# First input product: shift rows by TensorE, three tiles in step with h, weights fetched sooner

## Chip, core and metric

One core of a Trainium2 chip (trn2). The metric is the device time of one execution in microseconds (us), median of the runs of each kernel. PE is TensorE, DVE VectorE, ACT ScalarE, SP the engine whose queue issues all transfers here.

## What is computed

The whole program is four transformer layers with adaptive modulation. The change concerns its first step: a modulation row from the condition vector `c`, `h = x * (1 + sc1) + sh1`, and the first product `h @ w_in`.

```python
    c_act = jax.nn.silu(c)
    for l in range(DEPTH):
        mod = c_act @ ada_w[l] + ada_b[l]
        sh1, sc1, g1, sh2, sc2, g2 = [m[:, None, :] for m in jnp.split(mod, 6, axis=-1)]
        h = x * (1.0 + sc1) + sh1
        if l % 2 == 0:
            e = l // 2
            y = _even_mixer(h, ab_w_in[e], ab_w_out[e], lower_bounds[e], hgrn_norm_g[e],
                            attn_sinks[e], cos, sin)
...
def _even_mixer(h, w_in, w_out, lb, norm_g, sinks, cos, sin):
    z = h @ w_in
```

Here `x` has 512 tokens and 1024 features, `w_in` is 1024 x 2816 (22 tiles of 128 outputs). Everything is f32.

## The kernel before

Features lie on the 128 partitions, tokens along the free dimension, so `h` is eight k tiles `f` of 128 x 512. A product tile `g` sums over the eight k tiles. Each operand is split into a high and a low f32r part (`w_hi`, `w_lo`; `h_hi`, `h_lo`), and a product takes three passes per k tile: 24 matmuls of 128x512 a tile.

For each weight tile SP fetches `w_raw` (`sp_fetch`, 512 KB, two buffers, so tile g waits for `w_lo` of g - 2), ACT copies it to `w_hi` (`act_split`, which waits for product g - 2), DVE subtracts to get `w_lo` (`dve_split`), and PE multiplies (`pe_product`). Each engine's program is written out by hand in program order, and engines meet only at semaphores.

**Start.** `h` needs two modulation values per feature, the scale and the shift. One "job" is the row block of 128 features of `ada_w` (512 KB, features on partitions) times silu(c), which DVE does with a multiply and reduce (`dve_job`, L482). The list START has 16 jobs: scale f (number 2f) and shift f (number 2f + 1) for f = 0 to 7. `sp_start` issues for each f both jobs' rows and `x` of f; the weights of tile 0 come behind f = 2, those of tile 1 behind f = 3. For each f, ACT makes `h` (L533) and `h_hi` (L535), DVE `h_lo` (L570, `dve_low`). The splits of tiles 0 and 1 stand at f = 4 and 5. PE runs products 0 and 1 as a pair (`pe_pair`), tile 1 three k tiles behind.

**The input stage** (`sp_in1`, `act_in1`, `dve_in1`, `pe_in1`). Iteration n of DVE first splits tile n + 1, then does elementwise work of the gates, tables and chunk levels, and then the jobs of the list IN1 (24 more rows, for layer 0) that `IN1_SLOTS[n]` puts there. Their rows go to a ring of two buffers in `spare`. In SP's iteration n stands first the fetch of weight tile n + 3 (it waits for `w_lo` of tile n + 1), and then the fetches of IN1 rows j + 2 for the jobs j of slot n (each waits for job j). From tile 10 on PE has scores of the recurrence between the products.

## Time and profile before

| | |
|---|---|
| median of 3 runs | 2655.66 us (2654.42 to 2659.95) |
| profiled execution, its own time | 2648.78 us |
| its span | 2647.5 us |
| mean granted TensorE clock | 0.985 |
| PE busy | 2534.3 us, 96% of the span |
| DVE busy | 1725.3 us, 65% |
| ACT busy | 1056.3 us, 40% |
| first product matmul starts | 27.89 us |

Times inside a trace count from the start of the span. A busy share is a mean over stages with different limits; the stages that the change touches are the first 130 us.

### The profile page before, as it was taken

The page shows a single profiled execution, that of the slowest core. Times are in us where ns is not written, and L with a number is a line of the kernel's source. Part 1 is how long each engine was busy: PE and PEld are TensorE (multiplying, and loading weights), DVE is VectorE, ACT ScalarE, POOL GpSimd, SP SyncE. Part 2 cuts the span into 40 slices and gives each one's busy share as a digit, 9 for nine tenths or more (in the row PEclk, how much of TensorE's full clock was granted, in tenths as well). Part 3 has the DMA queues.
Part 4 walks back from the last instruction along what each step waited for, and adds up shares of the span by engine and source line. Part 5 has one row for each costly group of instructions (what it writes and reads, how often), then busy time and mean ns, then how long its engine had stood idle before and what let it go on. Part 6 is the DMA issues. An engine that isn't in the chain of part 4 may idle for free.

```text
span 2647.5 us, 31959 instructions
## 1 busy us (share of the span) xinstructions
PE 2534.3 (96%) x13016; PEld 2112.1 (80%) x13016; DVE 1725.3 (65%) x2369; ACT 1056.3 (40%) x1454; POOL 24.2 (1%) x31
## 2 busy tenths in 40 slices
PE   4998999999999999999989999999999999999998
PEld 3787788888778888778768888888888787788887
DVE  7886798887698778767534655235534686663553
ACT  3547442233454244443343433123324564442342
POOL 0000000000100000000000000000000000000000
PEclk9999999999999999999999999999999999999999
DMA  8432288654146666211101112112211111223222
GB/s 303 168 104 80 95 290 296 218 187 143 53 143 198 200 199 214 88 63 41 62 9 64 49 64 71 65 56 64 73 63 56 56 49 40 80 96 103 96 97 87
DMA packets 90369, 296.67 MB, mean 112 GB/s; under 512 B 9056, under 2 KB 22880, under 8 KB 89968
## 3 DMA queue, kind: packets, MB, share of 16 engines
q1 hardware_dynamic: 90224, 294.64, 33.5%
q8 instruction: 103, 1.69, 0.3%
q14 instruction: 42, 0.34, 0.0%
HBM read 289.88 MB, written 2.10 MB: 110 GB/s over the span
## 4 chain that ended last, share of the span: by engine, by line
PE 84%; DVE 9%; ACT 3%; issue 2%; DMA 1%; SPq 0%; DVEq 0%; ACTq 0%
PE ps L351 71%; PE ps L379 3%; PE ps L888 1%; PE ps L3124 1%; PE ps L3092 1%; DVE gatt L917 1%; DMA spare<-in_ada_w 1%; DVE w_lo L330 1%; PE ps L2470 1%; PE ps L3105 1%; DVE h_lo L570 1%; DMA m_start<-in_ada_w 1%; ACT w_hi L322 0%; DVE x L1697 0%; DVE gcomb L2867 0%
## 5 line engine op out<-in xcount | busy, mean ns | idle before, releaser
L351 PE MATMUL ps<-h_hi,w_hi 128*128 128x512 f32 (+1 forms) x2400 | 806.9, 372 | 13.8 <-DVE w_lo L330 12.4
L351 PE MATMUL ps<-h_lo,w_hi 128*128 128x512 f32 (+1 forms) x2400 | 796.7, 367 | 0.0
L351 PE MATMUL ps<-h_hi,w_lo 128*128 128x512 f32 (+1 forms) x2400 | 796.6, 367 | 0.0
L330 DVE TENSOR_TENSOR w_lo<-w_raw,w_hi 128x1024 fp32r<-128x1024 f32 (+2 forms) x319 | 414.0, 1298 | 428.6 <-ACT w_hi L322 427.6
L322 ACT ACTIVATE w_hi<-w_raw 128x1024 fp32r<-128x1024 f32 (+2 forms) x319 | 356.2, 1117 | 747.0 <-PE ps L351 715.2
L351 PEld LDWEIGHTS ps<-h_hi,w_hi 128*128 128x128 f32 x2400 | 451.1, 189 | 99.5 <-DVE w_lo L330 18.9
L351 PEld LDWEIGHTS ps<-h_hi,w_lo 128*128 128x128 f32 x2400 | 452.9, 189 | 76.0
L351 PEld LDWEIGHTS ps<-h_lo,w_hi 128*128 128x128 f32 x2400 | 453.2, 189 | 74.7 <-issue 1.4
L351 PE MATMUL ps<-g_hi,w_hi 128*128 128x512 f32 (+1 forms) x880 | 295.7, 369 | 0.8 <-DVE w_lo L330 0.8
L351 PE MATMUL ps<-g_lo,w_hi 128*128 128x512 f32 (+1 forms) x880 | 294.8, 368 | 0.0
L351 PE MATMUL ps<-g_hi,w_lo 128*128 128x512 f32 (+1 forms) x880 | 294.8, 368 | 0.0
L400 DVE SCALAR_TENSOR_TENSOR x<-ps,mods,x 128x512 f32<-128x512 f32 (+1 forms) x112 | 75.3, 690 | 194.7 <-PE ps L351 185.3
L482 DVE CUSTOM_DVE_ANT_0 m_raw<-m_raw,c_act,small 128x1024 f32<-128x1024 f32 x155 | 196.1, 1280 | 4.4 <-DMA m_raw<-in_ada_w 4.3
L351 PEld LDWEIGHTS ps<-g_hi,w_hi 128*128 128x128 f32 x880 | 165.3, 188 | 29.6 <-DVE w_lo L330 1.4
L351 PEld LDWEIGHTS ps<-g_lo,w_hi 128*128 128x128 f32 x880 | 165.3, 188 | 28.0 <-issue 0.5
L351 PEld LDWEIGHTS ps<-g_hi,w_lo 128*128 128x128 f32 x880 | 165.3, 188 | 28.0
L1785 ACT ACTIVATE g_hi<-gated 128x512 fp32r<-128x512 f32 (+1 forms) x88 | 60.4, 686 | 226.9 <-DVE gated L1844 226.9
L1831 DVE SCALAR_TENSOR_TENSOR conv_u<-ps,small,conv_u 128x510 f32<-128x510 f32 (+2 forms) x220 | 148.6, 692 | 3.1
L1780 ACT ACTIVATE silu_u<-conv_u 128x512 f32<-128x512 f32 (+1 forms) x88 | 60.4, 687 | 202.9 <-DVE conv_u L1831 202.9
L379 PE MATMUL ps<-h_hi,w_hi 128*128 128x512 f32 (+1 forms) x176 | 71.6, 422 | 46.8 <-DVE w_lo L330 27.9
L1846 DVE TENSOR_TENSOR g_lo<-gated,g_hi 128x512 fp32r<-128x512 f32 (+1 forms) x88 | 66.8, 759 | 66.2 <-ACT g_hi L1785 66.2
L1831 DVE SCALAR_TENSOR_TENSOR conv_v<-ps,small,conv_v 128x511 f32<-128x511 f32 (+1 forms) x132 | 82.9, 656 | 13.5 <-ACT conv_v L1773 11.9
(442 smaller groups left out, 2580.4 us busy)
## 6 DMA issues: line engine op xcount, KB each, us to landing
w_raw<-in_up SPq DMA_DIRECT2D x176, 512.0 KB, 3.5
m_raw<-in_w_mod SPq DMA_DIRECT2D x96, 512.0 KB, 3.5
w_raw<-in_down SPq DMA_DIRECT2D x64, 704.0 KB, 4.1
m_raw<-in_ada_w SPq DMA_DIRECT2D x59, 512.0 KB, 4.8
w_raw<-in_in SPq DMA_DIRECT2D x39, 512.0 KB, 3.5
...
```

Of the source, the lines that this page charges most:

```text
L322: act.activation(k.w_hi[s][:, 0:w], k.w_raw[s][:, 0:w], ACT.Copy).then_inc(*k.tick("w_hi", g))
L330: dve.tensor_tensor(k.w_lo[s][:, 0:w], k.w_raw[s][:, 0:w], k.w_hi[s][:, 0:w].bitcast(F32), ALU.subtract).then_inc(*k.tick("w_lo", g))
L351: last = pe.matmul(k.ps[:, product_bank(g, bank) if place is None else place, 0:tn], a[:, c, :], b[:, c, t0:t0 + tn], start=c == 0 and n = ...
L379: last = pe.matmul(k.ps[:, product_bank(t, bank), 0:tn], a, b[:, c, t0:t0 + tn], start=c == 0 and n == 0, stop=c == KD - 1 and n == 2)
L400: last = dve.scalar_tensor_tensor(x, k.ps[:, product_bank(g, bank), 0:tn], gates[bank], x, ALU.mult, ALU.add)
L482: dve.tensor_tensor_reduce(w, w, vector, 1.0, bias, ALU.mult, ALU.add, column(last)).then_inc(*k.tick("mods", job.key))
L570: k.nc.vector.tensor_tensor(k.h_lo[:, f, ts], value, k.h_hi[:, f, ts].bitcast(F32), ALU.subtract).then_inc(*k.tick("h_lo", key))
L888: last = pe.matmul(out, unit_of(lhs, rows, cols), right, start=True, stop=True)
L1780: act.activation(f["silu"][:, :], f["conv"][0][:, :], ACT.Silu).then_inc(*k.tick("silu", g))
L1785: act.activation(f["hi"][:, j, :], f["g"][:, :], ACT.Copy).then_inc(*k.tick("g_hi", (block, layer, half, j)))
L1831: last = dve.scalar_tensor_tensor(o, k.ps[:, product_bank(g, bank), lo - d:hi - d], w, o, ALU.mult, ALU.add)
L1846: dve.tensor_tensor(f["lo"][:, j, :], f["g"][:, :], f["hi"][:, j, :].bitcast(F32), ALU.subtract).then_inc(*k.tick("g_lo", key))
```

## The change

- Six of the eight shift rows (`SHIFTS`: f = 0 to 4 and 7) are no longer DVE jobs. Their weights come in another layout (`ada_first`, same 512 KB), and PE sums them with eight 128x1 matmuls in full f32 (`pe_shift`); DVE adds the bias (`dve_shift`).
- `pe_pair` is replaced by `START_ORDER`: tiles 0, 1 and 2 are worked k tile by k tile with the six sums between. A one-element entry is a shift sum, an entry (g, c) is k tile c of tile g. Tile 2 has weights in free columns beside `h_hi` and PSUM bank 5.
- On SP weights 0, 1 and 2 come behind f = 0, 1 and 2, and weight 3 behind f = 7. The iterations of the input stage now fetch weight n + 4. The constants in `small` come in two pieces, and the first two IN1 rows are issued in `sp_start`.
- Within each f, DVE now makes `h_lo` of f at once, except for f = 5 and 6, whose order is written out.
- ACT scales each `x` by alpha right after its `h_hi`, where before all eight came at the end.
- `IN1_SLOTS` puts 1, 1, 1, 1 jobs into iterations 0 to 3 (before 3, 3, 0, 1) and one more in each of 15 to 18 (0, 0, 1, 0 to 1, 1, 2, 1); 20 has one fewer. Slots 4 to 14 have the same counts in both.
- Far behind, at the attention, the first key's turn waits for both keys' swaps, and the first query's swap also waits for the second key's sum.

```diff
 def product_bank(g, bank):
+    if g == THIRD:
+        return THIRD_BANK
     return (1, 3, 0, 2)[g % 4] if in_four(g) else 2 * (g % 2) + bank
...
+        beside_high = self.h_hi[:, :, 0:CTX]
+        self.w_third = [beside_high[:, :, i * P:(i + 1) * P] for i in range(2)]
+        self.c_cols = self.coef[:, 0, 0, :]
...
+def weights(k, g):
+
+    if g == THIRD:
+        return k.w_third
+    return [w[g % 2][:, 0:ORDER[g][2] * P].rearrange("p (k n) -> p k n", n=P) for w in (k.w_hi, k.w_lo)]
+
+
+def buffer_before(g):
+    return None if g <= THIRD else {THIRD + 1: 1, THIRD + 2: 0}.get(g, g - 2)
...
+SHIFTS = (0, 1, 2, 3, 4, 7)
...
-IN1_SLOTS = _spread(IN1, [3.0, 3.0, 0.5, 0.5, 2.0, 2.0, 2.0, 1.0, 2.0, 0.0] + [0.45] * 7 + [0.3, 0.4, 1.6, 1.6, 0.0])
+IN1_SLOTS = _spread(IN1, [1, 1, 1, 1, 2, 2, 2, 1, 2, 0, 1, 0, 1, 0, 1, 1, 1, 2, 1, 2, 1, 0])
...
+FIRST_COLS = 192
+
+
 def sp_start(k):
+
     sp, ins = k.nc.sync, k.ins
+    sp.dma_start(k.c_cols, ins["c_cols"]).then_inc(*k.tick("small", "c", 16))
+    sp.dma_start(k.small[:, 0:FIRST_COLS], ins["small"][:, 0:FIRST_COLS]).then_inc(*k.tick("small", "first", 16))
     sp.dma_start(k.c_act[:, 0, :], ins["c_rows"][:, 0:D].to_broadcast([P, D])).then_inc(*k.tick("c_load", "first", 16))
-    sp.dma_start(k.small[:, :], ins["small"]).then_inc(*k.tick("small", None, 16))
     for f in range(KD):
         sp_job_fetch(k, START, 2 * f)
-        sp_job_fetch(k, START, 2 * f + 1)
+        if f in SHIFTS:
+            sp.dma_start(k.m_start[2 * f + 1], ins["ada_first"][f, :, :]).then_inc(*k.tick(f"shift_load{f}", None, 16))
+        else:
+            sp_job_fetch(k, START, 2 * f + 1)
         sp.dma_start(k.x[:, f, LATS], ins["x"][:, f, :]).then_inc(*k.tick(f"x_load{f}", None, 16))
-        if f in (2, 3):
-            sp_fetch(k, f - 2)
+        if f <= THIRD:
+            sp_fetch(k, f)
+    sp_fetch(k, 3)
+    sp.dma_start(k.small[:, FIRST_COLS:], ins["small"][:, FIRST_COLS:]).then_inc(*k.tick("consts", "small", 16))
+    for n in range(IN1_RING):
+        sp_job_fetch(k, IN1, n)
     sp.dma_start(k.mean[:, :].bitcast(I32), ins["positions"].to_broadcast([P, LAT])).then_inc(*k.tick("consts", "positions", 16))
     sp.dma_start(k.ident[:, :], ins["ident"]).then_inc(*k.tick("consts", None, 16))
-    sp_fetch(k, 2)
...
 def act_start(k):
+
     act = k.nc.scalar
+    act.wait_ge(*k.seen("small", "first"))
+    act.activation(k.c_cols, k.c_cols, ACT.Silu).then_inc(*k.tick("c_cols"))
     act.wait_ge(*k.seen("c_load", "first"))
     act.activation(k.c_act[:, 0, :], k.c_act[:, 0, :], ACT.Silu).then_inc(*k.tick("c_act", "first"))
+    act_split(k, 0)
     for f in range(KD):
-        h = k.tmp[f % 2][:, :]
-        if f in (4, 5):
-            act_split(k, f - 4)
+        h, x = k.tmp[f % 2][:, :], k.x[:, f, LATS]
         act.wait_ge(*k.seen(f"x_load{f}"))
+        act.wait_ge(*k.seen("mods", START[2 * f].key))
         act.wait_ge(*k.seen("mods", START[2 * f + 1].key))
         if f >= 2:
             act.wait_ge(*k.seen("h_lo", ("first", f - 2)))
-        act.activation(h, k.x[:, f, LATS], ACT.Identity, scale=k.mod(0, 0, 1, f), bias=k.mod(0, 0, 0, f)).then_inc(*k.tick("first_value", f))
+        act.activation(h, x, ACT.Identity, scale=k.mod(0, 0, 1, f), bias=k.mod(0, 0, 0, f)).then_inc(*k.tick("first_value", f))
         act.wait_ge(*k.seen("first_value", f))
         act.activation(k.h_hi[:, f, LATS], h, ACT.Copy).then_inc(*k.tick("h_hi", ("first", f)))
-    for f in range(KD):
-        x = k.x[:, f, LATS]
+        if f in (1, 2):
+            act_split(k, f)
         act.activation(x, x, ACT.Copy, scale=ALPHA).then_inc(*k.tick("x_scaled", ("first", f)))
...
+def shift_sum(k, f):
+    return k.ps[:, 2 * (f % 4), f:f + 1]
+
+
+def pe_shift(k, f):
+
+    pe = k.nc.tensor
+    pe.wait_ge(*k.seen("c_cols"))
+    pe.wait_ge(*k.seen(f"shift_load{f}"))
+    if f >= 4:
+        pe.wait_ge(*k.seen("mods", START[2 * (f - 4) + 1].key))
+    w = k.m_start[2 * f + 1].rearrange("p (k n) -> p k n", n=P)
+    for c in range(KD):
+        last = pe.matmul(shift_sum(k, f), w[:, c, :], k.c_cols[:, c:c + 1], start=c == 0, stop=c == KD - 1)
+    last.then_inc(*k.tick("shift_summed", f))
+
+
+def dve_shift(k, f):
+    dve = k.nc.vector
+    dve.wait_ge(*k.seen("shift_summed", f))
+    dve.tensor_tensor(k.mod(0, 0, 0, f), shift_sum(k, f), k.col("ada_b", f), ALU.add).then_inc(*k.tick("mods", START[2 * f + 1].key))
...
     for f in range(KD):
         dve_job(k, START, 2 * f)
-        dve_job(k, START, 2 * f + 1)
-        if f:
-            dve_low(k, "first", f - 1, LATS, k.tmp[(f - 1) % 2][:, :])
-        if f in (4, 5):
-            dve_split(k, f - 4)
-    dve_low(k, "first", KD - 1, LATS, k.tmp[(KD - 1) % 2][:, :])
+        if f == 6:
+            low(5)
+        if f in SHIFTS:
+            dve_shift(k, f)
+        else:
+            dve_job(k, START, 2 * f + 1)
+        if f == 0:
+            dve_split(k, 0)
+        if f == 7:
+            low(6)
+        if f not in (5, 6):
+            low(f)
+        if f in (1, 2):
+            dve_split(k, f)
...
+START_ORDER = [(0,), (0, 0), (1,), (0, 1), (1, 0), (2,), (1, 1), (0, 2), (3,), (1, 2), (2, 0), (4,), (2, 1), (0, 3), (1, 3), (2, 2),
+               (0, 4), (1, 4), (2, 3), (0, 5), (1, 5), (2, 4), (7,), (0, 6), (1, 6), (2, 5), (1, 7), (0, 7), (2, 6), (2, 7)]
...
 def sp_in1(k):
     sp, g0 = k.nc.sync, BASE["in1"]
-    for n in range(IN1_RING):
-        sp_job_fetch(k, IN1, n)
     for n in range(22):
-        sp_fetch(k, g0 + n + 3)
+        if n < 21:
+            sp_fetch(k, g0 + n + 4)
...
-    pe_pair(k, g0, LAT, k.h_hi, k.h_lo, [("h_lo", ("first", c)) for c in range(KD)])
-    for n in range(2, 22):
+    pe_start(k)
+    for n in range(3, 22):
...
     for n in range(22):
-        if n:
+        if n in (1, 2):
+            dve_split(k, g0 + n + 2)
+        if n >= 4:
             dve_split(k, g0 + n + 1)
...
-    if p:
-        sp.wait_ge(*k.seen("roped", ("q", p - 1, "sum")))
+    sp.wait_ge(*k.seen("roped", ("q", p - 1, "sum") if p else ("k", 1, "sum")))
...
-    dve.wait_ge(*(k.seen("swap", (key[1], 1)) if key[0] == "q" else k.seen(f"swap_key{key[1]}", 1)))
+    dve.wait_ge(*(k.seen("swap", (key[1], 1)) if key[0] == "q" else k.seen("swap", ("key", 1, 1))))
```

What stands on each engine now. On SP in the input stage, before (`w_raw` rows are weight tiles, here tiles 5 to 9; `spare` rows are IN1 rows; a wait on `mods` is for the job two earlier):

```order
L312 DMA w_raw_56<-in_in 128x1024 [waits w_lo]
L312 DMA w_raw_55<-in_in 128x1024 [waits w_lo]
L464 DMA spare<-in_ada_w 128x4x256 [waits mods]
L312 DMA w_raw_56<-in_in 128x1024 [waits w_lo]
L464 DMA spare<-in_ada_w 128x4x256 [waits mods] x2
L312 DMA w_raw_55<-in_in 128x1024 [waits w_lo]
L464 DMA spare<-in_ada_w 128x4x256 [waits mods] x2
L597 DMA mean<-in_reset 128x512 [waits load,tables]
L598 DMA rstd<-in_rot 128x384
L312 DMA w_raw_56<-in_in 128x1024 [waits w_lo]
L464 DMA spare<-in_ada_w 128x4x256 [waits mods] x2
```

and now, the same weight tiles:

```order
L320 DMA w_raw_56<-in_in 128x1024 [waits w_lo]
L486 DMA spare<-in_ada_w 128x4x256 [waits mods]
L320 DMA w_raw_55<-in_in 128x1024 [waits w_lo]
L486 DMA spare<-in_ada_w 128x4x256 [waits mods]
L320 DMA w_raw_56<-in_in 128x1024 [waits w_lo]
L486 DMA spare<-in_ada_w 128x4x256 [waits mods]
L320 DMA w_raw_55<-in_in 128x1024 [waits w_lo]
L486 DMA spare<-in_ada_w 128x4x256 [waits mods] x2
L320 DMA w_raw_56<-in_in 128x1024 [waits w_lo]
L486 DMA spare<-in_ada_w 128x4x256 [waits mods] x2
```

Before, the IN1 rows that slot 4 frees stand behind the fetch of tile 7, which waits for the split of tile 5; now they stand behind the fetch of tile 8, which waits for the split of tile 6.

On DVE in the input stage now, the jobs of slot 5, the split of tile 7, the jobs of slot 6 and the split of tile 8 (rows with `spare` are jobs and wait for their transfer, `mods` rows read their sum, `w_lo` rows are splits):

```order
L504 ISA spare,mods_63<-spare,c_act,small 128x4x256 [waits job_load0]
L504 ISA mods_63 128x1
L504 ISA spare,mods_63<-spare,c_act,small 128x4x256 [waits job_load1]
L504 ISA mods_63 128x1
L353 TENSOR_TENSOR w_lo_60<-w_raw_56,w_hi_58 128x1024 [waits w_hi]
L504 ISA spare,mods_63<-spare,c_act,small 128x4x256 [waits job_load0]
L504 ISA mods_63 128x1
L504 ISA spare,mods_63<-spare,c_act,small 128x4x256 [waits job_load1]
L504 ISA mods_63 128x1
L353 TENSOR_TENSOR w_lo_59<-w_raw_55,w_hi_57 128x1024 [waits w_hi]
```

Between these splits stand the same number of jobs as before; they are IN1 rows 6 to 9 where they were rows 9 to 12. The rows 8 and 9 stand right behind the split on which the SP row ahead of their fetch waits.

On PE at the start now behind the sum of f = 0 (`ps<-coef` are shift sums, with `coef` holding silu(c) as columns; `w_hi_57` is tile 0, `w_hi_58` tile 1):

```order
L372 MATMUL ps<-h_hi,w_hi_57 128x512 [waits h_lo,w_lo]
L372 MATMUL ps<-h_lo,w_hi_57 128x512
L372 MATMUL ps<-h_hi,w_lo_59 128x512
L590 MATMUL ps<-coef,m_start_82 128x1 [waits shift_load1,c_cols]
L590 MATMUL ps<-coef,m_start_82 128x1 x7
L372 MATMUL ps<-h_hi,w_hi_57 128x512 [waits h_lo]
L372 MATMUL ps<-h_lo,w_hi_57 128x512
L372 MATMUL ps<-h_hi,w_lo_59 128x512
L372 MATMUL ps<-h_hi,w_hi_58 128x512 [waits h_lo,w_lo]
L372 MATMUL ps<-h_lo,w_hi_58 128x512
L372 MATMUL ps<-h_hi,w_lo_60 128x512
L590 MATMUL ps<-coef,m_start_84 128x1 [waits shift_load2,c_cols]
```

Before, the first rows were k tiles 0 to 3 of product 0 with nothing else between. Now the sum of f = 1 stands behind k tile 0 of product 0, which waits for `h_lo` of f = 0, and the sum of f = 2 behind k tile 0 of product 1, which waits for the split of tile 1.

## Rows read from the trace of the kernel before

**Rows 1.** The page, part 4: shares of the chain that ended last, by engine.
```profile
PE 84%; DVE 9%; ACT 3%; issue 2%; DMA 1%; SPq 0%; DVEq 0%; ACTq 0%
```

**Rows 2.** Waits of PE up to 220 us: total us, times, longest.
```profile
PE ps L351 <- DVE w_lo L330: 10.0, 6, 4.3
```

**Rows 3.** Timeline to 40 us, DVE and ACT: start us, us, instruction, [idle before].
```profile
8.00 1.28 DVE L482 CUSTOM_DVE_ANT_0 m_start<-m_start,c_act,small 128x1024 f32<-128x1024 f32 x1 [1.18 <-DMA m_start<-in_ada_w]
...
23.46 1.28 DVE L482 CUSTOM_DVE_ANT_0 m_start<-m_start,c_act,small 128x1024 f32<-128x1024 f32 x1 [1.34 <-DMA m_start<-in_ada_w]
...
37.45 0.81 ACT L533 ACTIVATE tmp<-x,mods 128x512 f32<-128x512 f32 x1 [1.53 <-DVE mods L482]
...
38.29 0.63 ACT L535 ACTIVATE h_hi<-tmp 128x512 fp32r<-128x512 f32 x1
...
38.96 0.69 DVE L570 TENSOR_TENSOR h_lo<-tmp,h_hi 128x512 fp32r<-128x512 f32 x1 [0.99 <-ACT h_hi L535]
```

**Rows 4.** Timeline to 40 us, PE: neighbouring matmuls early and later.
```profile
29.31 0.63 PE L379 MATMUL ps<-h_hi,w_hi 128*128 128x512 f32 x1
...
29.73 0.63 PE L379 MATMUL ps<-h_lo,w_hi 128*128 128x512 f32 x1
...
35.46 0.39 PE L379 MATMUL ps<-h_hi,w_hi 128*128 128x512 f32 x1
...
35.69 0.39 PE L379 MATMUL ps<-h_lo,w_hi 128*128 128x512 f32 x1
```

**Rows 5.** Timeline, PE: two bursts of full-f32 matmuls.
```profile
2065.66 1.05 PE L3073 MATMUL ps<-ones,tmp 128*128 128x1 f32 x8 [0.69 <-ACT tmp L3228]
...
245.84 3.35 PE L1267 MATMUL ps<-ident,z 128*128 128x128 f32 x16 [4.37 <-DVE z L1430]
```

**Rows 6.** Timeline, PE: the first matmul after idle time.
```profile
47.71 0.79 PE L351 MATMUL ps<-h_hi,w_hi 128*128 128x512 f32 x1 [4.29 <-DVE w_lo L330]
...
94.41 0.50 PE L351 MATMUL ps<-h_hi,w_hi 128*128 128x512 f32 x1 [2.17 <-DVE w_lo L330]
```

**Rows 7.** Windows: busy of PE, PEld, DVE, ACT, POOL; granted clock; DMA; GB/s.
```profile
95.00:97.50 2.50, 2.50 (x8) 1.91 (x7) 0.64 (x3) 1.68 (x2) 0.00 (x0) 0.52 1.00 354
...
735.00:737.50 2.50, 2.40 (x6) 1.18 (x5) 2.50 (x6) 2.10 (x3) 0.00 (x0) 0.50 0.18 74
```

**Rows 8.** Timeline, DVE: its waits for IN1 rows between 40 and 56 us.
```profile
44.90 1.42 DVE L482 CUSTOM_DVE_ANT_0 spare<-spare,c_act,small 128x1024 f32<-128x1024 f32 x1 [2.63 <-DMA spare<-in_ada_w]
...
50.37 1.28 DVE L482 CUSTOM_DVE_ANT_0 spare<-spare,c_act,small 128x1024 f32<-128x1024 f32 x1 [1.51 <-DMA spare<-in_ada_w]
...
54.06 1.28 DVE L482 CUSTOM_DVE_ANT_0 spare<-spare,c_act,small 128x1024 f32<-128x1024 f32 x1 [2.40 <-DMA spare<-in_ada_w]
```

**Rows 9.** Timeline, DVE: split of tile 5, a gate part behind it, split of tile 10.
```profile
67.54 1.22 DVE L330 TENSOR_TENSOR w_lo<-w_raw,w_hi 128x1024 fp32r<-128x1024 f32 x1
...
68.75 1.22 DVE L1105 TENSOR_SCALAR z<-z 128x2048 f32<-128x2048 f32 x1
...
98.64 1.22 DVE L330 TENSOR_TENSOR w_lo<-w_raw,w_hi 128x1024 fp32r<-128x1024 f32 x1
```

**Rows 10.** Waits from 60 to 200 us: total us, times, longest.
```profile
DVE spare L482 <- DMA spare<-in_ada_w: 6.4, 6, 2.0
...
DVE w_lo L330 <- ACT w_hi L322: 6.2, 6, 2.5
```

**Rows 11.** Chain of waits, 40 to 130 us: transfers of IN1 rows on it.
```profile
67.65 3.88 DMA spare<-in_ada_w
...
72.88 5.66 DMA spare<-in_ada_w
```

**Rows 12.** Timeline at 125 us: split of tile 13, and PE's last work before product 13.
```profile
125.95 1.22 DVE L330 TENSOR_TENSOR w_lo<-w_raw,w_hi 128x1024 fp32r<-128x1024 f32 x1
...
126.93 1.02 PE L1226 MATMUL ps<-z,rstd 128*128 128x512 f32 x2
```

**Rows 13.** Timeline, DVE, at the key turns of the attention.
```profile
2051.39 0.75 DVE L3384 SCALAR_TENSOR_TENSOR k_raw<-k_raw,small,acos 128x512 f32<-128x512 f32 x1 [5.95 <-ACT tmp L3188]
```

More of the change, by code:

```diff
@@ L342, in pe_product @@
             pe.wait_ge(*k.seen(*key))
[L343 to L344 removed]
+    wh, wl = weights(k, g)
     for c in part:
```

48 lines of the change are left out of this document (30 added, 18 removed).

## Prediction

> **What bounds the kernel now.** I read the page first: PE is busy 96% of the span (table) and holds 84% of the chain that ended last [rows 1], so a local change is worth only the time at which PE waits. The waits of PE up to 220 us put 10.0 us, in six pieces, on the low weight parts behind tile 1 [rows 2], beside the first start at 27.9 us of the table. The timeline then shows where two of them stand: 4.29 us at 47.7 us (tile 2) and 2.17 us at 94.4 us (tile 9) [rows 6]. Last I read DVE beside them. Product 9 begins when DVE's split is done, and near 127 us DVE ends the split of tile 13 at 127.2 while PE's work ahead of product 13 ends at about 127.4 [rows 12]. The reader is to see that two engines are level there: whatever makes DVE late at tile 10 makes PE late at tile 13, undiminished. So the sum follows DVE from the end of the last `h_lo`, T, to the split of tile 5, to that of tile 10. Before, T is 38.96 + 0.69 = 39.65 us [rows 3].
>
> **The start: T.** Two paces compete. *Transfers.* DVE waited for START row 0 until 8.00 and for row 8 until 23.46 us [rows 3]. Between the two lie eight rows (4.19 MB), four pieces of `x` (1.05 MB) and two weight tiles (1.05 MB): 6.29 MB in 15.46 us, 407 GB/s. At that rate the last shift row of the change, with one weight tile more (+1.3 us) and 0.34 MB of constants fewer (-0.8 us) ahead of it, lands near 34.9 us. With its sum and the path to `h_lo` (below) the transfers alone would allow T = 39.4.
>
> *The loop.* A shift sum ends, DVE adds the bias (about 0.2 us, estimate), ACT makes `h` and `h_hi`, DVE `h_lo`: 37.45 to 38.29 to 38.96 to 39.65, so 2.2 us [rows 3], together with the add and the semaphores about 2.5. The matmuls of a k tile are three times 0.23 us at 2.4 GHz or 0.42 us at 1.2 GHz [rows 4]: 0.7 or 1.3 us. A sum is eight full-f32 matmuls with one column; no row has eight. Four of them (eight records) took 1.05 us, and sixteen records at the low clock 3.35 us [rows 5]: 1.9 and 3.3 us, the bounds. The first sum, from 8.5 us, has a cold engine, so `h_lo` of f = 0 is ready near 14.4. From there the order of PE closes a loop: the sum of f = 1 stands behind k tile 0 of product 0, that of f = 2 behind the split of tile 1 (1.4) and k tile 0 of product 1, that of f = 3 behind k tile 2 of product 0. At the high clock the next three `h_lo` come at 14.4 + 0.7 + 1.9 + 2.5 = 19.5, then 19.5 + 1.4 + 0.7 + 1.9 + 2.5 = 26.0, then 31.1; at the low clock at 21.5, 30.0, 37.1. For f = 4 DVE's own order rules (a job of 1.2 us, then 2.5): 34.8 or 40.8. Two jobs and the same path follow for f = 5: 39.4 or 45.4.
>
> Here PE has run out of ready k tiles for some 2.5 us. After 2.17 us without work [rows 6] the granted clock read 0.52, almost all at 1.2 GHz, from 95.0 to 97.5 us, and near 735 us, where short waits stood between k tiles, it read 0.50 with PE busy 2.40 of 2.50 us [rows 7]. So three k tiles (3.9) and the sum of f = 7 (3.3) follow slowly, and 2.5 more: T = 49.1 with a fast first half, 55.1 with a slow one. If the clock stayed high throughout, DVE's two last jobs and two turns of ACT would set T = 45. I take T = 50, near the middle of 45 to 55, because rows 5 leave the sum's price open by 1.4 us and it stands four times in the loop. **Term 1: 50.0 - 39.65 = +10.4 us** (bounds +5.4 and +15.4). The six jobs that DVE no longer does cost it nothing and earn nothing here, since they are replaced by waiting for PE and ACT.
>
> **From T to the split of tile 5.** Before it took from 39.65 to 67.54 + 1.14 = 68.7 us [rows 3, 9], 29.0 us. Three jobs move out (3 x 1.2), the split of tile 2 is already done (1.2), and the waits for IN1 rows of 2.63, 1.51 and 2.40 us [rows 8] go, as these rows are issued ahead and only one job stands at a time: -11.3. Against it, the split of tile 3 waits for product 1 and ACT, about 0.6 more than the job beside it covers. **Term 2: -10.7 us.** This is the change's real gain, and it contains PE's 4.29 us wait.
>
> **From the split of tile 5 to that of tile 10.** In the SP rows of the change the fetch of weights n + 4 now stands ahead of slot n's IN1 rows. Both the old and the new weight fetch wait for the split two tiles earlier, so the weights come no sooner, but the rows behind them wait one split longer. In DVE's rows, 8 and 9 are wanted right behind the very split that lets SP go on. So a transfer that was hidden in part is now open. A row took 3.88 us from issue to landing alone and 5.66 beside a weight tile [rows 11]; as the weight is issued first and takes 1.3 us at 407 GB/s, I take 5.2, and 6.5 for a second row. What DVE has to do between split and job hides some: in iteration 4 a gate part and a job (2.4; the gate part is in [rows 9]), in 5 small parts (0.9), in 6 nothing, in 7 all (its row came with the pair before), in 8 a job (1.2). The waits are 2.8, 4.3 + 0.1, 5.2 + 0.1, 0 and 4.0: 16.5 us, against 6.4 before in all of 60 to 200 us [rows 10], all of them, by the timeline, between the splits of 67.54 and 98.64 [rows 9]. **Term 3: +10.1 us**; with 3.9 us for each transfer +4.9, with 5.7 +12.1. PE has slack against this only if its products are longer than the iterations; at 5.5 to 7.4 us they are shorter than 7.6 to 9.
>
> The Trainium skill, "DMA: Bandwidth & Descriptors", section Rules for kernel authors, says to issue a transfer early, compute, and wait late, so that its fixed cost overlaps; the same page's section Anatomy of one DMA — SWDGE (gpsimd) path puts that cost at about 2 us, for transfers that GpSimd issues. By that figure 512 KB at 407 GB/s would take an estimated 3.3 us, and term 3 would be near +2.5. The rule speaks against this edit, the row of 3.88 us is longer than the figure, and the sum goes by the row.
>
> **Later.** From tile 10 to 13 DVE's work is unchanged. Behind tile 13 PE leads, and DVE waited 6.2 us in six pieces for ACT [rows 10], which cover the jobs moved into iterations 15 to 18 but for some 0.5 us (0 to 2.5). **Term 4: +0.5.** Scaling `x` between ACT's other steps costs at most 0.5 us a turn and lies in DVE's job time; the eight in a row that delayed tile 2's split are in term 2. The longer wait of the first key's turn is hidden: DVE then idled 5.95 us at the second key [rows 13]. [...]
>
> **Sum.** 10.4 - 10.7 + 10.1 + 0.5 = **+10.3 us**. The profiled execution of before took 2648.78 us, 1.3 over its span, and would become 2659.1; it lies 6.9 us under the median shown, whose three runs spread over 5.5 us. I forecast a median of 2655.66 + 10.3 = **2666 us**. A measurement here can tell about 0.2%, 5.3 us, from no change.
>
> **Rivals.**
> - *h keeps pace with the transfers, and IN1 rows are late.* T = 39.4: -0.2 - 10.7 + 10.1 + 0.5 = -0.3, so 2655 us, no change. For it speaks that half of the loop's links are short; against it that every `h_lo` up to f = 3 needs a sum that stands behind the previous one. The middle ground (T = 45, rows landing in 3.9 us, +0.1 us) gives the same time. Chance 0.20.
> - *Faster: everything at the transfers' pace.* One mechanism, the queue: rows of 512 KB land fast enough that both the start and the IN1 ring follow it. T = 39.4 and 3.9 us a row: -0.2 - 10.7 + 4.9 + 0.5 = -5.5, 2650 us, and less if the ring waits no longer than before (-10.4, 2645). It decides once the waits for IN1 rows add under 5.4 us at T = 39.4. Chance 0.18.
> - *The forecast*, PE's loop in the start and late rows. Chance 0.62, all of it slower by over 0.2%; its own range is 2661 to 2674.
> - *The change doesn't do what it says* holds for one part: weights from tile 4 on are not fetched sooner. That is inside the forecast.
>
> **The numbers.** The range reaches to the rivals of no change and some way to the faster one, and up to T = 55 with rows landing late (15.4 - 10.7 + 12.1 + 0.5 = +17.3, 2673), and a little over: 2650 to 2675. Faster by over 0.2%: 0.18; within: 0.20; slower: 0.62.
>
> **What would show it.** The first sum at about 8.5 us; matmuls of the first stage at 0.43 us spacing for most of it; the last `h_lo` at 50 us (45 to 55), and PE waiting for `h_lo` of f = 5. The split of tile 5 near 68 us, level with before. Then DVE waits of 3 to 5 us for `spare` in four iterations, the split of tile 10 near 109 instead of 98.64 us, PE idle ahead of most products from 5 to 10. I would be wrong if a sum cost well under 2 us, if PE's clock rose early, so that T came near 40, or if the rows landed before DVE asks.

## The result, and the profile after

The changed kernel took 2678.71 us (median of four executions, 2674.82 to 2679.98) beside 2655.04 us for the kernel before in the same comparison (2651.52 to 2659.95): ratio 1.009, 95% interval 1.0074 to 1.0107, so 23.7 us slower. The forecast was 2666 us in 2650 to 2675, slower at 0.62. The direction and the two places of loss were right; the loss was more than twice the size given, and the median lies above the range. The profiled execution took 2678.56 us, span 2677.2, 29.8 more than the profiled one of before; of these, 6.3 are the distance of before's profiled execution from its own median.

The page's chain still belongs to PE, and DVE's share rose, [rows 1]:

```profile
PE 83%; DVE 10%; ACT 4%; issue 2%; DMA 1%; SPq 0%; ACTq 0%; DVEq 0%
```

The waits of the changed kernel up to 220 us (us in total, times, longest). PE's wait for low weight parts, which the change was to shorten, grew from 10.0 [rows 2] to 13.7, and three waits are new: PE's for `h_lo`, PE's for the first shift row, and DVE's for the sums.

```profile
DVE spare L504 <- DMA spare<-in_ada_w: 22.5, 6, 5.5
DVE mods L597 <- PE ps L590: 18.3, 6, 4.2
...
PE ps L372 <- DVE w_lo L353: 13.7, 6, 4.0
...
PE ps L372 <- DVE h_lo L653: 9.7, 5, 2.7
PE ps L590 <- DMA m_start<-in_ada_first: 9.6, 1, 9.6
```

The start on PE, from the timeline (start, duration, instruction, idle time before it and what ended it). L590 is a shift sum, L372 a k tile of a product.

```profile
9.56 3.54 PE L590 MATMUL ps<-coef,m_start 128*128 128x1 f32 x16 [9.56 <-DMA m_start<-in_ada_first]
15.77 0.76 PE L372 MATMUL ps<-h_hi,w_hi 128*128 128x512 f32 x1 [2.67 <-DVE h_lo L653]
17.18 3.41 PE L590 MATMUL ps<-coef,m_start 128*128 128x1 f32 x16
23.16 0.79 PE L372 MATMUL ps<-h_hi,w_hi 128*128 128x512 f32 x1 [2.57 <-DVE h_lo L653]
26.08 3.41 PE L590 MATMUL ps<-coef,m_start 128*128 128x1 f32 x16
...
39.54 1.92 PE L590 MATMUL ps<-coef,m_start 128*128 128x1 f32 x16
48.87 0.50 PE L372 MATMUL ps<-h_hi,w_hi 128*128 128x512 f32 x1 [2.45 <-DVE h_lo L653]
52.01 3.41 PE L590 MATMUL ps<-coef,m_raw 128*128 128x1 f32 x16
```

A sum is sixteen records in 3.41 us at the low clock and in 1.92 at the high one, and five of the six ran at the low one. Between them PE waits for `h_lo`, and the next sum stands behind that k tile: the closed loop of the prediction is there to be seen, three turns of 7.5 to 9 us. Behind the wait of 2.45 us the matmuls stand at the low clock's spacing from 49.91 us on and the last sum is slow again; the granted clock of the window is 0.50 (columns as in [rows 7]):

```profile
50.00:55.00 5.00, 5.00 (x21) 4.52 (x20) 1.23 (x4) 1.97 (x3) 0.00 (x0) 0.50 0.00 0
```

DVE waited for that sum and then made the last two `h_lo`. T is 57.30 + 0.69 = 57.99 us, where it was 39.65 [rows 3]:

```profile
55.45 0.16 DVE L597 TENSOR_TENSOR mods<-ps,small 128x1 f32<-128x1 f32 x1 [4.23 <-PE ps L590]
55.53 0.68 DVE L653 TENSOR_TENSOR h_lo<-tmp,h_hi 128x512 fp32r<-128x512 f32 x1
57.30 0.69 DVE L653 TENSOR_TENSOR h_lo<-tmp,h_hi 128x512 fp32r<-128x512 f32 x1 [1.09 <-ACT h_hi L571]
...
62.26 1.23 DVE L353 TENSOR_TENSOR w_lo<-w_raw,w_hi 128x1024 fp32r<-128x1024 f32 x1 [3.07 <-ACT w_hi L345]
```

DVE in the iterations behind it: `spare` is an IN1 row that had to land, L353 the split at the iteration's end (those of tiles 5, 6, 7 and 10 are shown, to be read beside [rows 9, 10]).

```profile
76.94 1.22 DVE L353 TENSOR_TENSOR w_lo<-w_raw,w_hi 128x1024 fp32r<-128x1024 f32 x1
...
83.51 1.29 DVE L504 CUSTOM_DVE_ANT_0 spare<-spare,c_act,small 128x1024 f32<-128x1024 f32 x1 [2.94 <-DMA spare<-in_ada_w]
84.72 1.22 DVE L353 TENSOR_TENSOR w_lo<-w_raw,w_hi 128x1024 fp32r<-128x1024 f32 x1
91.89 1.29 DVE L504 CUSTOM_DVE_ANT_0 spare<-spare,c_act,small 128x1024 f32<-128x1024 f32 x1 [5.26 <-DMA spare<-in_ada_w]
...
94.46 1.22 DVE L353 TENSOR_TENSOR w_lo<-w_raw,w_hi 128x1024 fp32r<-128x1024 f32 x1
101.22 1.28 DVE L504 CUSTOM_DVE_ANT_0 spare<-spare,c_act,small 128x1024 f32<-128x1024 f32 x1 [5.54 <-DMA spare<-in_ada_w]
...
118.62 1.28 DVE L504 CUSTOM_DVE_ANT_0 spare<-spare,c_act,small 128x1024 f32<-128x1024 f32 x1 [3.88 <-DMA spare<-in_ada_w]
119.83 1.22 DVE L353 TENSOR_TENSOR w_lo<-w_raw,w_hi 128x1024 fp32r<-128x1024 f32 x1
```

SP's queue shows what the rows waited behind: in each iteration `w_raw` is issued first, right behind the split, and the two rows 0.4 us later.

```profile
85.97 0.33 SPq L320 DMA_DIRECT2D w_raw<-in_in  x1
86.35 1.22 SPq L486 DMA_DIRECT2D spare<-in_ada_w  x2
```

### The profile page after: what moved, and what is told of

Its sections match the earlier page's. It is cut to its first block, busy times and chain, and to the rows that moved or that the text cites. A ratio compares the mean times of both kernels' runs of the same rounds, so it can differ in the third digit from the quotient of the medians.

```text
span 2677.2 us, 32161 instructions
## 1 busy us (share of the span) xinstructions
PE 2563.3 (96%) x13112; PEld 2137.9 (80%) x13112; DVE 1718.3 (64%) x2363; ACT 1059.2 (40%) x1455; POOL 23.9 (1%) x31
## 4 chain that ended last, share of the span: by engine, by line
PE 83%; DVE 10%; ACT 4%; issue 2%; DMA 1%; SPq 0%; ACTq 0%; DVEq 0%
PE ps L372 69%; PE ps L400 3%; DMA spare<-in_ada_w 1%; PE ps L3209 1%; DVE w_lo L353 1%; PE ps L3177 1%; DVE gatt L1003 1%; PE ps L974 1%; PE ps L590 1%; PE ps L3190 1%; PE ps L2556 1%; DVE h_lo L653 1%; PE ps L1981 1%; ACT w_hi L345 0%; DVE spare L504 0%
## 5 line engine op out<-in xcount | busy, mean ns | idle before, releaser
L372 PE MATMUL ps<-h_hi,w_hi 128*128 128x512 f32 (+1 forms) x2408 | 814.1, 373 | 28.2 <-DVE w_lo L353 15.9
L372 PE MATMUL ps<-h_lo,w_hi 128*128 128x512 f32 (+1 forms) x2408 | 804.1, 369 | 0.0
L372 PE MATMUL ps<-h_hi,w_lo 128*128 128x512 f32 (+1 forms) x2408 | 803.7, 369 | 0.0
L353 DVE TENSOR_TENSOR w_lo<-w_raw,w_hi 128x1024 fp32r<-128x1024 f32 (+2 forms) x318 | 412.8, 1298 | 426.9 <-ACT w_hi L345 426.0
L372 PEld LDWEIGHTS ps<-h_hi,w_hi 128*128 128x128 f32 x2408 | 454.9, 190 | 117.2 <-DVE w_lo L353 24.9
L372 PEld LDWEIGHTS ps<-h_hi,w_lo 128*128 128x128 f32 x2408 | 456.7, 190 | 77.5
L372 PEld LDWEIGHTS ps<-h_lo,w_hi 128*128 128x128 f32 x2408 | 456.7, 190 | 74.8 <-issue 1.2
L372 PE MATMUL ps<-g_hi,w_hi 128*128 128x512 f32 (+1 forms) x880 | 295.7, 369 | 0.8 <-DVE w_lo L353 0.8
L372 PE MATMUL ps<-g_hi,w_lo 128*128 128x512 f32 (+1 forms) x880 | 294.8, 368 | 0.0
L372 PE MATMUL ps<-g_lo,w_hi 128*128 128x512 f32 (+1 forms) x880 | 294.8, 368 | 0.0
L372 PEld LDWEIGHTS ps<-g_hi,w_hi 128*128 128x128 f32 x880 | 165.3, 188 | 29.6 <-DVE w_lo L353 1.4
L372 PEld LDWEIGHTS ps<-g_lo,w_hi 128*128 128x128 f32 x880 | 165.3, 188 | 28.2 <-issue 0.5
L372 PEld LDWEIGHTS ps<-g_hi,w_lo 128*128 128x128 f32 x880 | 165.3, 188 | 27.7
L498 DVE CUSTOM_DVE_ANT_0 m_term<-m_raw,c_act,small 128x1024 f32<-128x1024 f32 x64 | 81.8, 1278 | 0.0
```

The source lines that it names most:

```text
L353: dve.tensor_tensor(low, raw_weights(k, g), high.bitcast(F32), ALU.subtract).then_inc(*k.tick("w_lo", g))
L372: last = pe.matmul(k.ps[:, product_bank(g, bank) if place is None else place, 0:tn], a[:, c, :], b[:, c, t0:t0 + tn], start=c == 0 and n = ...
L498: dve.tensor_tensor_reduce(k.m_term[n % 2][:, :], w, k.c_act[:, 1, :], 1.0, bias, ALU.mult, ALU.add, column(1)).then_inc(*k.tick("mods", ( ...
```

## The experiments

Ten kernels ran. Each is read at four points of its trace and not only by its time: T, and the starts of DVE's splits of tiles 5, 10 and 22. Times are us; the ratio is to the kernel before in the same comparison. Each trace is one execution, so the points have a spread of their own:

- T differs between kernels whose start is the same program: 57.99, 56.62 and 56.23 us (after, rows_first, slots_back), 45.11 and 47.11 (sums_early, both), 41.04 to 42.66 (the four without sums). Up to 2.0 us of a difference in T is therefore no effect of an edit, nor is a shift of that size that a later point inherits from T.
- From the split of tile 10 to that of tile 22 the kernels with the changed kernel's rows and order agree within 0.6 us (104.76 to 105.30 us). From tile 5 to tile 10 the same ones take 42.9 to 46.5 us, and DVE's waits for rows in it add up to 18.1 to 21.6.

```
                              T     split 5  split 10  split 22   profiled   median   ratio (95%)
before                      39.65    67.54     98.64    199.64     2648.78   2655.04
after (the change)          57.99    76.94    119.83    225.01     2678.56   2678.71  1.0090 (1.0074 to 1.0107)
rows_first                  56.62    75.37    107.70    208.25     2670.35   2668.25  1.0049 (1.0028 to 1.0070)
sums_early                  45.11    62.90    106.97    212.11     2661.87   2666.19  1.0052 (1.0035 to 1.0068)
both                        47.11    64.79     95.17    196.32     2657.86   2647.84  0.9981 (0.9960 to 1.0002)
no_sums                     41.29    59.48    104.24    209.00     2673.49   2674.50  1.0070 (1.0043 to 1.0098)
no_sums_rows_first          41.04    59.56     90.21    190.76     2645.66   2645.22  0.9977 (0.9960 to 0.9995)
fill_gaps                   57.33    75.06    119.07    224.37     2676.61   2675.45  1.0077 (1.0050 to 1.0104)
sums_half                   48.21    65.93    112.45    217.69     2672.68   2672.44  1.0063 (1.0034 to 1.0092)
slots_back                  56.23    81.83    127.34    230.03     2682.93   2682.05  1.0108 (1.0083 to 1.0133)
even_rows                   42.66    60.74     87.42    192.53     2641.54   2643.64  0.9963 (0.9948 to 0.9977)
old_table                   42.21    69.18    101.12    201.63     2655.99   2655.81  1.0013 (0.9995 to 1.0031)
```

Executions of one kernel differ by up to 21 us, in part for a reason that lies behind split 22 and is told in the last section, so small differences of the medians say less than the four points do.

**rows_first.** The order of issue within an iteration is undone.

```diff
     for n in range(22):
-        if n < 21:
-            sp_fetch(k, g0 + n + 4)
         if n == 0:
+            sp_fetch(k, g0 + 4)
             sp.wait_ge(*k.seen("mods", START[-1].key))
 ...
         for j in IN1_SLOTS[n]:
             sp_job_fetch(k, IN1, j + IN1_RING)
+        if 0 < n < 21:
+            sp_fetch(k, g0 + n + 4)
```

> One part of the change is undone: in SP's order each iteration of the first input product issues its IN1 row fetches ahead of the weight fetch n + 4, not behind it; the start stays as changed. Theory A (late rows, terms 3 and 4): DVE's waits for rows between the splits of tiles 5 and 10 fall from 18 us to about 6 as before, the stretch from 42.9 to about 31 us, and the late row of iteration 19 (4.2 us) goes too: 2678.7 - 11.8 - 4.2 = 2663 us (2659 to 2668). Rival B (the rows are late because the DMA queues are full or because the start is late, whatever the order of issue): the waits stay, 2676 to 2681 us. The last h_lo stays at 58 us in both.

From the split of tile 5 to that of tile 10 it took 32.3 us instead of 42.9 (31.1 before), and split 22 came 16.8 us sooner. DVE's wait for rows in that stretch is

```profile
DVE spare L504 <- DMA spare<-in_ada_w: 6.2, 6, 1.6
```

where the changed kernel has

```profile
DVE spare L504 <- DMA spare<-in_ada_w: 18.1, 5, 5.5
```

Theory A holds in the trace at its full size; B falls, for T (56.6) is within the spread of T, the rows are the same, and only their place in the queue differs. Of the 16.8 us, 1.4 were there at T. The median, 2668.25, fell by 10.5 us and not 16, and lies just above Theory A's 2659 to 2668. The profiled execution of this kernel lost 10 us between 1473 and 2036 us (last section); whether the others did, no trace shows.

**sums_early.** Only the order of PE's work in the start.

```diff
-START_ORDER = [(0,), (0, 0), (1,), (0, 1), (1, 0), (2,), (1, 1), (0, 2), (3,), (1, 2), (2, 0), (4,), (2, 1), (0, 3), (1, 3), (2, 2),
-               (0, 4), (1, 4), (2, 3), (0, 5), (1, 5), (2, 4), (7,), ...
+START_ORDER = [(0,), (1,), (0, 0), (2,), (0, 1), (1, 0), (3,), (1, 1), (0, 2), (4,), (1, 2), (2, 0), (2, 1), (0, 3), (1, 3), (2, 2),
+               (0, 4), (1, 4), (2, 3), (7,), (0, 5), (1, 5), (2, 4), ...
```

> Only TensorE's order in the start is changed: each shift sum stands one step sooner, behind nothing but work that is ready before its rows land, and the sum of f = 7 ahead of the k tiles of f = 5. Theory A (the sums stand behind k tiles that wait for the previous h_lo, a closed loop): the last h_lo falls from 58.0 to 44 to 48 us, and the total by 10 to 14 us, 2665 to 2669 us. Rival B (the cost of a sum at 1.2 GHz, 3.4 us, and DVE's own order set the pace, wherever the sums stand): the last h_lo stays above 54 us and the total within 4 us of 2678.7. The waits for IN1 rows stay at some 18 us in both.

T fell to 45.11 us, split 22 by 12.9 and the median by 12.5: Theory A. Its PE rows show the second sum ahead of the first k tile and not behind it:

```profile
10.39 3.55 PE L590 MATMUL ps<-coef,m_start 128*128 128x1 f32 x16 [10.39 <-DMA m_start<-in_ada_first]
14.90 3.54 PE L590 MATMUL ps<-coef,m_start 128*128 128x1 f32 x16 [0.97 <-DMA m_start<-in_ada_first]
18.31 0.77 PE L372 MATMUL ps<-h_hi,w_hi 128*128 128x512 f32 x1
...
25.71 2.14 PE L590 MATMUL ps<-coef,m_start 128*128 128x1 f32 x16
```

The sums cost as much as before until 25.7 us; what is gone is the way round through DVE and ACT between two of them. The sums of f = 3, 4 and 7 ran at the high clock here, the first of them but for its beginning, and took 2.14, 1.84 and 1.92 us. In the kernel of the next experiment, whose start is the same, the sums of f = 3 and 4 took 3.41 us each, and T was 47.11. Against rows_first, from which that kernel differs in nothing but `START_ORDER`, the order is worth 9.5 us of T.

**both.** The two edits together.

> The two edits together: IN1 rows issued ahead of the weight fetch, and each shift sum one step sooner. If the two causes are separate and in series, as the sum of terms says, the gains add: 2678.7 - 16 - 12 = 2651 us (2646 to 2656), about level with the kernel before. If they share one cover (the earlier start is eaten by rows that are then asked for sooner), the total stays above 2658 us.

Split 22 came 28.7 us sooner than in the changed kernel; the two edits alone gave 16.8 and 12.9, together 29.7. The missing 1.0 is within the spread of T, so they are two separate costs in series. 2647.84 us is within the expected 2646 to 2656, and its interval against the kernel before just includes 1: no change is shown.

**no_sums.** All eight shift rows are DVE jobs again; the six sums are gone from `START_ORDER`, whose k tiles keep their order (not shown).

```diff
-SHIFTS = (0, 1, 2, 3, 4, 7)
+SHIFTS = ()
 ...
     for f in range(KD):
         dve_job(k, START, 2 * f)
-        if f == 6:
-            low(5)
-        if f in SHIFTS:
-            dve_shift(k, f)
-        else:
-            dve_job(k, START, 2 * f + 1)
-        if f == 0:
-            dve_split(k, 0)
-        if f == 7:
-            low(6)
-        if f not in (5, 6):
-            low(f)
-        if f in (1, 2):
-            dve_split(k, f)
+        dve_job(k, START, 2 * f + 1)
+        if f:
+            low(f - 1)
+        if f in (1, 2, 3):
+            dve_split(k, f - 1)
+    low(KD - 1)
```

> The shift sums are taken off TensorE: all eight shift rows are DVE jobs with their old fetches, h_lo of f behind the jobs of f + 1 as before; what stays of the change is the three tiles begun k tile by k tile, the weights fetched sooner and the order of SP in the input product. Theory A (the sums are what made the start late, the rest of the start is a gain and late rows a loss): the last h_lo near 41 us, the split of tile 5 near 60 to 63 us, and the total 2678.7 - 17 = about 2662 us (2658 to 2666), still slower than before by the late rows. Rival B (the third weight tile fetched ahead, or the k tiles of three products in one order, made the start late): the last h_lo stays past 50 us and the total above 2670 us.

T is 41.29 and split 5 at 59.48 us, near Theory A's 41 and 60 to 63, and split 22 came 16.0 us sooner. B falls: with the third weight tile and the three products in one order T stands 1.6 us behind before, 1.4 to 3.0 in the four traces with this start. The total was not as expected: the median is 2674.5 where 2662 was forecast, so by the time alone Rival B would have won. The trace of its profiled execution (2673.49) is 9.4 us behind before at split 22 and 24.7 at the end; of these 15.3, 10.2 are the loss behind 1473 us again, and the rest comes in small steps that I did not follow.

**sums_half.** Each sum has four of its eight matmuls; half of each shift sum is left out.

```diff
-    for c in range(KD):
-        last = pe.matmul(shift_sum(k, f), w[:, c, :], k.c_cols[:, c:c + 1], start=c == 0, stop=c == KD - 1)
+    for c in range(KD // 2):
+        last = pe.matmul(shift_sum(k, f), w[:, c, :], k.c_cols[:, c:c + 1], start=c == 0, stop=c == KD // 2 - 1)
```

> The changed kernel with each shift sum cut to four of its eight matmuls, so that half of every sum is left out: the price of a sum alone is halved, the order stays. Theory A (a sum of 3.4 us stands five times in the loop: f = 0, 1, 2, 3 and 7): each costs 1.7 less, T falls by 7 to 9 us to 49 to 51 us, and the total by as much, 2670 to 2672 us. Rival B (transfers or DVE set the pace): T stays within 2 us of 58, total 2677 to 2680 us.

T fell by 9.8 us to 48.21. The sums of f = 0 to 3 each cost 1.7 us less, that of f = 7 2.5 less, since it also met the high clock:

```profile
9.36 1.84 PE L590 MATMUL ps<-coef,m_start 128*128 128x1 f32 x8 [9.36 <-DMA m_start<-in_ada_first]
14.76 0.77 PE L372 MATMUL ps<-h_hi,w_hi 128*128 128x512 f32 x1 [3.56 <-DVE h_lo L653]
16.18 1.70 PE L590 MATMUL ps<-coef,m_start 128*128 128x1 f32 x8
```

What became of it is read from the `h_lo` of each f, against the changed kernel. That of f = 0 came 1.0 us sooner (0.2 of it from an earlier first sum), since ACT was still at the split of tile 0 when the sum was ready, and DVE waited for it:

```profile
12.55 1.23 DVE L353 TENSOR_TENSOR w_lo<-w_raw,w_hi 128x1024 fp32r<-128x1024 f32 x1 [1.16 <-ACT w_hi L345]
```

Those of f = 1, 2 and 3 gained 1.7 more each, f = 4 and 5 only 0.2 together, and f = 6 another 3.4, 2.5 from the sum and the rest from k tiles at the high clock. So the price of a sum goes into T undiminished in four turns, and in part in the first. Some of the gain is lost later (split 22 is only 7.3 sooner): it took 46.5 us from split 5 to split 10 against 42.9. The row transfers in the chain of waits took 5.4 to 7.7 us there, where the changed kernel's took 4.7 to 6.3; no row tells why.

**fill_gaps.** Work that nobody reads keeps PE busy while `h` is made.

```diff
+    def fill(n, a, b):
+        for _ in range(n):
+            k.nc.tensor.matmul(k.ps[:, 7, 0:b.shape[1]], a, b, start=True, stop=True)
+
     for step in START_ORDER:
+        if step == (0, 5):
+            fill(6, weights(k, 0)[0][:, 0, :], k.h_hi[:, 0, LATS])
         if len(step) == 1:
             pe_shift(k, step[0])
+            if step[0] in (0, 1, 2):
+                fill(2 if step[0] == 2 else 6, k.m_start[1].rearrange("p (k n) -> p k n", n=P)[:, 0, :], k.c_cols[:, 0:1])
```

> The changed kernel, with work added that nobody reads: 6 repeats of a sum's first matmul behind the sums of f = 0 and 1, 2 behind that of f = 2, and 6 matmuls of k tile 0 ahead of k tile 5 of product 0, so that TensorE has no idle time of 2.5 us while h comes back from DVE and ACT. Theory A (the gaps keep the clock at 1.2 GHz, and that is what took T from some 49 to 58 us): the clock rises in the first half as it did at 25.7 us with the sums one step sooner, sums of f = 3 and 7 take 1.9 instead of 3.4 us, T falls to 50 to 54 us, total 2671 to 2675. Rival B (the clock is not the issue, the loop is): T stays at 57 to 61 us, total 2678 to 2682 us.

A miss for Theory A: T is 57.33, in B's range. The median, 2675.45, lies between the two ranges and tells nothing. PE was busy nearly throughout (the second number of each row: 5.00, 4.90, 4.99 and 5.00 us of each 5), and yet the sums still took 3.41 us up to 42 us.

```profile
10.00:15.00 5.00, 5.00 (x24) 4.95 (x24) 2.08 (x4) 3.02 (x4) 0.00 (x0) 1.00 1.03 418
15.00:20.00 5.00, 4.90 (x21) 4.60 (x21) 1.20 (x2) 0.00 (x0) 0.00 (x0) 1.00 1.03 408
20.00:25.00 5.00, 4.99 (x17) 4.10 (x18) 3.12 (x4) 2.91 (x4) 0.00 (x0) 1.00 1.03 405
25.00:30.00 5.00, 5.00 (x23) 4.87 (x22) 0.32 (x3) 0.77 (x1) 0.00 (x0) 1.00 1.04 406
```

Only the last sum was quick, 1.84 us, as it also was in rows_first and slots_back, which have the same order and no added work; T is in the range of theirs (56.23 to 57.99 with the changed kernel). So filling these gaps with this work bought nothing; other work was not tried. (The clock column reads 1.00 here although neighbouring matmuls stand 0.43 us apart: in the first 45 us it has to be read from the spacing.)

**slots_back.** The old table of IN1 rows, nothing else undone: three rows each in iterations 0 and 1.

```diff
-IN1_SLOTS = _spread(IN1, [1, 1, 1, 1, 2, 2, 2, 1, 2, 0, 1, 0, 1, 0, 1, 1, 1, 2, 1, 2, 1, 0])
+IN1_SLOTS = _spread(IN1, [3.0, 3.0, 0.5, 0.5, 2.0, 2.0, 2.0, 1.0, 2.0, 0.0] + [0.45] * 7 + [0.3, 0.4, 1.6, 1.6, 0.0])
```

> The changed kernel with the kernel before's table of which IN1 rows belong to which iteration (three each in iterations 0 and 1), nothing else undone. It tells whether the late rows come from the new table or from the order of issue within an iteration. Theory A (order of issue): iterations 4 to 8 hold the same rows in both tables, so the waits between the splits of tiles 5 and 10 stay at some 18 us; three jobs return ahead of the split of tile 5 and cost about what term 2 counted for them, 5 to 8 us, and the late row of iteration 19 (4.2 us) may go: 2678 to 2684 us. Rival B (the table): the waits between splits 5 and 10 fall to 6 us, total 2663 to 2672 us.

Theory A. From T to the end of split 5 it took 26.7 us against 20.1, and the waits between splits 5 and 10 stayed, 20.7 us against 18.1: the table is not what makes the rows late. Behind the split of tile 10 it gave back 2.5 us (the 4.41 us wait of iteration 19 is gone).

**no_sums_rows_first.** The edits of no_sums and rows_first together.

> Two parts of the change are undone together: the shift sums are DVE jobs again, and IN1 row fetches stand ahead of the weight fetch n + 4. What stays: three tiles begun k tile by k tile and the weights of the start fetched sooner. From the traces so far the split of tile 22, against 199.64 us before, moved by +25.4 in the changed kernel, by +8.6 with rows first alone and by +9.4 without sums alone. Theory A (separate causes in series): the gains add, the split of tile 22 comes near 25.4 - 16.8 - 16.0 = -7.4, at 192 us, and the total is 2653 - 7 = 2646 us or less, faster than the kernel before. Rival B (with the start at its fastest the rows of the ring come at the transfers' pace and take half of it back): the split of tile 22 at 196 us or later, total 2650 us or more.

Split 22 at 190.76 us, 8.9 ahead of before, and 2645.22 us: Theory A, and faster than the kernel before by 0.05 to 0.4%. T itself is 1.4 us later than before; the gain is made from T to the split of tile 5, 18.5 us against 27.9. Of the 8.9 us the profiled execution had 3.1 left at the end.

**old_table.** The same with the old table of rows.

> The same version with the kernel before's table of IN1 rows (three each in iterations 0 and 1), so that of the whole change only the three tiles begun k tile by k tile and the order and time of the start's fetches stay. With the changed kernel's start this table cost 6.7 us from the last h_lo to the split of tile 5 and gave back 2.5 us at iteration 19. Theory A (the table is a part of the gain, the earlier weights and the third tile the other): the split of tile 22 moves from 190.7 to 194 to 198 us, still ahead of 199.64 of before; total 2649 to 2654 us. Rival B (the table is all the gain): the split of tile 22 at 199 us or later, total 2655 us or more.

Split 22 at 201.63, 2.0 us behind before, and 2655.81 us. Rival B, and a miss for me: without the new table nothing of the gain is left. T comes 2.6 us later than before, and with three rows each in iterations 0 and 1 DVE again waits for them; from T to the split of tile 5 it took 27.0 us, before 27.9, with the new table 18.5. So the third tile begun early and the weights fetched sooner earned nothing measurable by themselves, and what is worth something on this start is the thinner table. Whether that table would earn as much on the start of the kernel before, no run shows: a gain that needs both is not ruled out.

**even_rows.** On top of no_sums_rows_first: one row in each of iterations 0 to 16.

```diff
-IN1_SLOTS = _spread(IN1, [1, 1, 1, 1, 2, 2, 2, 1, 2, 0, 1, 0, 1, 0, 1, 1, 1, 2, 1, 2, 1, 0])
+IN1_SLOTS = _spread(IN1, [1] * 17 + [2, 1, 2, 2, 0])
```

> The faster version so far (shift sums off TensorE, IN1 rows ahead of the weight fetch) with a table of one IN1 row in each of iterations 0 to 16, and 2, 1, 2, 2, 0 in the last five, so that no iteration of 4 to 8 needs two rows. Its split of tile 13 stood at 118 us and of tile 22 at 190.7 us, with 7.1 us of DVE waiting for rows in between 38 and 98 us. Theory A (the pairs in iterations 4 to 8 still cost waits, and DVE sets the pace up to tile 13): two jobs fewer before tile 13 (2.4 us) and some 3 us of waits gone, the split of tile 13 near 113 us and that of tile 22 near 186 to 188 us, total 3 to 5 us below 2645. Rival B (TensorE or the weight fetches set the pace once DVE waits less, and the rows moved to 9, 11 and 13 stand where DVE has its longest work): the split of tile 22 within 1.5 us of 190.7, total the same.

DVE's waits for rows from 38 to 118 us are down to 0.7 us, from 6.6, but its waits for ACT grew (5.4 us in four pieces for weight splits, from 1.2). Split 22 came at 192.53, 1.8 later than without this edit, in neither range; but 1.6 of the 1.8 stood there at T already, where the two kernels are the same program. From T to split 22 they take 149.9 and 149.7 us, which is Rival B. Up to the split of tile 10 it gained 4.4 us, with four jobs and the row waits gone from iterations 4 to 8; the two jobs more in iterations 9 to 11 cost 2.4 and the two more behind tile 13 cost 2.1.

```profile
DVE w_lo L353 <- ACT w_hi L345: 5.4, 4, 3.0
DVE hk L1198 <- ACT z L1123: 2.5, 1, 2.5
...
DVE spare L504 <- DMA spare<-in_ada_w: 0.7, 1, 0.7
```

Its time, 2643.64 us at 0.9963 (0.9948 to 0.9977) of before, is the lowest measured, but its interval overlaps that of the version without the edit, and the stretch up to split 22 does not favour it. What can be said is that both are faster than the kernel before.

## Why the prediction was wrong in size

- **Term 1, the step that failed.** "I take T = 50, near the middle of 45 to 55." T was 57.99, so the term is +18.3 and not +10.4. The order of the loop was right; the choice of its pace was not. The slow ledger of the prediction, 55.1, was the one that happened: PE stood at the low clock for five of six sums, and a sum at that clock takes 3.41 us, the upper bound drawn from [rows 5]. The other 2.9 us are 1.2 from a later start (first sum at 9.56 instead of 8.5), some 0.4 in each of three turns, and about 0.8 at f = 4, of which the last steps gave a little back. Nor was it bad luck of one execution: the four traces with this order of PE (after, rows_first, slots_back, fill_gaps) have T at 56.2 to 58.0. The sum of f = 7 was slow only in the changed kernel's trace; at 1.84 us in the other three it leaves T above 56 all the same. The kernel before had a row that spoke for the slow side: until 29.73 its matmuls stood at the low clock [rows 4], though there PE had nothing to do until 27.89. Halving the sums (T -9.8) and taking each one step forward (T -12.9, and -9.5 from rows_first to both) show both factors of the loop, price and place.
- **What was argued for the middle and did not hold:** that with a fast first half the three sums in it might be at 1.9 us. In the six kernels with whole sums none of f = 0 to 3 ran at the high clock all through. Two sums came near (2.14 us for f = 3 in sums_early, 2.19 for f = 2 in slots_back), and filling PE's gaps did not bring it.
- **Term 2, T to the split of tile 5:** -8.9 measured, -10.7 forecast. The moved rows were worth 6.6 us (slots_back). The miss is at the split of tile 3, where DVE sat 3.07 us for ACT and not 0.6 beyond its job. And "the change's real gain" was credited in part to the split of tile 2 done early; by old_table 8.5 us of this stretch belong to the table of rows and 0.9 to all the rest, which T loses again.
- **Term 3, late rows:** +11.8 measured, +10.1 forecast, waits of 2.94, 5.26, 5.54 + 0.52, 0 and 3.88 us for the forecast 2.8, 4.4, 5.3, 0 and 4.0. The mechanism is shown by rows_first, which differs in the order of issue alone and has 6.2 us. In the chain of waits of the changed kernel the transfers on it took

```profile
78.56 4.93 DMA spare<-in_ada_w
86.94 6.29 DMA spare<-in_ada_w
96.67 6.34 DMA spare<-in_ada_w
113.94 4.65 DMA spare<-in_ada_w
```

  The two of 6.3 are the second of a pair, the others single, each behind a weight tile. By the fixed cost of about 2 us that the Trainium skill gives for transfers issued by GpSimd ("DMA: Bandwidth & Descriptors", section Anatomy of one DMA — SWDGE (gpsimd) path), the estimate in the prediction was 3.3 us a row; the rows here are issued by SP and take longer, 4.65 to 6.34 us, near the 5.2 and 6.5 that the sum used. The same page's rule to issue early and wait late (Rules for kernel authors) is what the trace bears out: the rows were issued one split later, and 11.8 us of transfer came to light.
- **Term 4, later:** +4.2 at the split of tile 22, forecast +0.5 (0 to 2.5). The same mechanism again, which I had stopped looking for behind tile 10: iteration 19 asks for its second row at once, and DVE waits; iteration 20 waits for its one row. With the rows issued first (rows_first) the stretch from tile 10 to tile 22 is 4.6 us shorter.

```profile
211.40 1.29 DVE L504 CUSTOM_DVE_ANT_0 spare<-spare,c_act,small 128x1024 f32<-128x1024 f32 x1 [4.41 <-DMA spare<-in_ada_w]
...
222.22 1.28 DVE L504 CUSTOM_DVE_ANT_0 spare<-spare,c_act,small 128x1024 f32<-128x1024 f32 x1 [2.02 <-DMA spare<-in_ada_w]
```

  Sum at split 22: 18.3 - 8.9 + 11.8 + 4.2 = 25.4, the distance in the table (225.01 - 199.64). All four terms missed to the same side. Between the forecast sum, +10.3, and the two profiled executions, +29.8, term 1 makes 7.9 us, term 2 1.8, term 3 1.7, term 4 3.7, and 4.4 were lost behind split 22, where the sum had nothing.
- **Level engines.** That a delay of DVE at tile 10 passes to tile 13 undiminished held: +21.2 at both.
- **The key turn's longer wait** stayed covered: DVE waited 1.08 us for the first key's swap, 0.51 before, and still idled 5.53 us at the second key, [rows 13].
- **The rivals.** Both needed T near 39.4, and h did not keep pace with the transfers in any kernel with the sums in it (45.11 at best). Nor would that alone have been enough for no change: with T = 41 and the late rows left in (no_sums), split 22 is still 9.4 us behind. The middle ground, rows that land in 3.9 us, did not come either.
